# Two of the four weight loads of each expert group moved from SyncE's queue to GpSimd's

## The chip, the cores and the metric

One NeuronCore of a Trainium2 chip runs the whole program. The metric is the device time of one execution in microseconds (us); a kernel's time is the median of its runs. The engines are TensorE (PE: matmuls, and PEld for its weight loads), VectorE (DVE), ScalarE (ACT), GpSimd (POOL) and SyncE (SP). They run on their own and wait for one another by semaphores. Loads from the main memory (HBM) into the on-chip memory (SBUF) are issued by an engine into a queue, and 16 DMA engines carry them out. SyncE's loads go into what the profile calls the hardware queue (q1), GpSimd's into the software queue (q0).

## What is computed

One layer of a decoder for 256 prompt tokens and 8 x 4 sample tokens: a mixer with three kinds of heads, and behind it a mixture of 32 experts, which is the part that matters here. Each token takes the best of 4 expert groups and the best two of that group's 8 experts:

```python
def run(args):
    e, tok = args
    xb = x_pad[tok]
    return (jax.nn.silu(xb @ w_gate[e]) * (xb @ w_up[e])) @ w_down[e]
```

The model's width is 2048, an expert's inner width 512, all in float32. So each expert has three matrices of 4 MB, and the 32 experts together have 403 MB of weights, each read once.

## The kernel before

The mixer comes first and is not touched by the change. Behind it the experts are worked off in 8 steps (QUADS, the index `p`) of four experts (XQ, the index `x` from 0 to 3). Each expert has up to 32 token slots, so the slots of four experts fill the 128 partitions.

A step has six groups (GROUPS, the index `g`): the two halves of `w_gate`, the two of `w_up` and the two of `w_down`. A group has four units, one for each of the four experts; a unit is half a matrix, 2048 KB, as 128 rows of 16 KB, and is loaded by one DMA (`load_unit`, L727). The buffers hold seven units (`whole`, `group_unit`): x = 0 and 1 of all groups go around three of them, so that x = 0 of group G takes the place of x = 1 of group G-2, and x = 1 of G that of x = 0 of G-1; x = 2 and x = 3 have two each, for even and odd groups. So when PE has finished group G-1, four buffers come free together: for x = 1 of group G, and for x = 0, 2 and 3 of group G+1.

SyncE issues all these loads in one order (`ring_loads`, L742): x = 0, 2, 3, then a wait for PE's count of finished groups (`units_used`, or `yst_filled` behind a step's last group), then x = 1. One semaphore of three (`group_in[g % 3]`) counts the landings of a group, 16 for each unit. PE (`pair_pe`, L2417) waits ahead of each group until all four units have landed (L2426, L2476), multiplies them (64 matmuls, L2439 for gate and up, L2480 for down) and counts the group as finished. The selection of the next step's tokens and the adding of the results (L2398, L2414) run on PE between groups. The first step has loads of its own order (L760 to L794). In the last step the second half of the last unit comes in 16 pieces by columns (`load_last_columns`, L735).

GpSimd issues other loads earlier in the program: state matrices (L889, L899), memory values (L932) and pages of cached values (L929). After L951 it has nothing more to do.

Of the kernel before, what the change touches and what calls it, by code (L numbers as in the profile page):

```python
# [6 lines left out]
D = 2048  # L7
# [3 lines left out]
NB, NL = 8, 4  # L11
# [4 lines left out]
HF, HG, HM = 6, 6, 4  # L16
# [21 lines left out]
XQ = P // SLOTS  # L38
QUADS = NE // XQ
GROUPS = 6  # L40
FRONT = 4480
GPQ = GROUPS - 1
RING = 7
RING_DONE = [128 * QUADS] * 3 + [0] * 3


def build(nc, x_prompt, x_sample, cache_fox_k, cache_fox_v, cache_fox_logf, cache_mem_k, cache_mem_v,
# [15 lines left out]
    w_gate_r = w_gate_e[0].rearrange("e (q p k) n -> e q p k n", q=2, p=P)  # L63
    w_up_r = w_up_e[0].rearrange("e (q p k) n -> e q p k n", q=2, p=P)
    w_down_r = w_down_e[0].rearrange("e (q p k) n -> e q p k n", q=2, p=P)
    w_down_q = w_down_e[0].rearrange("e (q p) n -> e q p n", q=4)
# [9 lines left out]
    with ctx:  # L76
# [161 lines left out]
        def group_unit(g, x):  # L238
            if x < 2:
                return whole[(0, 1, 4)[(2 * g + x) % 3]]  # L240
            return whole[((2, 5), (3, 6))[x - 2][g % 2]]
# [175 lines left out]
        group_in = unit_in[0:3]  # L417
# [7 lines left out]
        units_used = sem("units_used")  # L425
# [13 lines left out]
        yst_filled = sem("yst_filled")  # L439
# [24 lines left out]
        s_loaded = [sem(f"s_loaded{n}") for n in range(2)]  # L464
# [23 lines left out]
        v_loaded = sem("v_loaded")  # L488
# [4 lines left out]
        q_set = sem("q_set")  # L493
        d_scored = sem("d_scored")
        v_in, V_IN0 = (v_loaded, s_loaded[0]), (0, 16 * HG // 2)
        mv_loaded, MV0 = s_loaded[1], 16 * HG // 2
        d_row, d_row_min, d_spread = lb_diff, lb_exp, ssq_clear
        mem1_rcp = gains_set
# [82 lines left out]
        def _(sp):  # L581
# [153 lines left out]
            def load_last_columns():  # L735
                for c in range(4):
                    cols = slice(c * 512, (c + 1) * 512)
                    for x in range(XQ):
                        sp.dma_start(group_unit(GROUPS - 1, x)[:, D + c * 512:D + (c + 1) * 512],
                                     w_down_q[(QUADS - 1) * XQ + x, 3, :, cols]).then_inc(last_in[c], 16)  # L740

            def ring_loads(p, last=False):  # L742
                for g in range(GROUPS):
                    for x in (0, 2, 3, 1):
                        if x == 1:
                            if g == 0:
                                sp.wait_ge(yst_filled, p * 4)
                            else:
                                sp.wait_ge(units_used, p * GPQ + g)
                        if last and g == GROUPS - 1:  # L750
                            load_last_unit(x)
                        else:
                            load_unit(p, g, x)
                if last:
                    load_last_columns()

            def load_first(g, x):
# [76 lines left out]
        def _(pool):  # L834
# [114 lines left out]

            pool.wait_ge(wo_filled, 9)  # L950
            pool.memset(h_scaled[:, 2, :], 0.0).then_inc(consts_set, 1)  # L951


        @block.scalar
# [879 lines left out]
        def _(pe):  # L1834
# [550 lines left out]
            for t, (t0, w) in enumerate(TILES):  # L2385
# [3 lines left out]
                last = pe.matmul(o, tri_le[0:w, 0:w], chosen[0:w, t, :], start=(t == 0), stop=True)  # L2389
# [13 lines left out]
            def scatter(p, parts, last_pair=False):  # L2403
                for n in parts:
# [6 lines left out]
                    if n >= 4:  # L2411
# [2 lines left out]
                    pe.matmul(PS[0:w, 2 + n % 4, :], gate_slot[:, t0:t0 + w], yslot[:, c * 512:(c + 1) * 512],  # L2414
                              start=True, stop=True).then_inc(part_filled, 1)

            def pair_pe(p, first=False, last_pair=False):  # L2417

                if not first:
                    pe.wait_ge(xg_drained, p * 4 + 4)  # L2420
                for which in range(2):
                    for q in range(2):
                        g = 2 * which + q
                        if first and g == 1:
                            gather(0, range(9, KC))
                        pe.wait_ge(group_in[g % 3], p * 128 + (64 * (g // 3) + 64))  # L2426
                        if first and g == 2:
                            pe.wait_ge(half_in, HALF_IN0 + 48)
                        for k in range(8):
                            kk = 8 * q + k  # L2430
                            if first and g == 0 and k == 4:
                                last.then_inc(half_used, 1)
                                gather(0, range(5, 9))
                            if first and which == 0 and k % 4 == 0:
                                pe.wait_ge(xg_drained, kk // 4 + 1)
                            for x in range(XQ):
                                wt = ahead if first and (g, x) == (1, 1) else group_unit(g, x)
                                wt = wt.rearrange("p (k n) -> p k n", n=FFW)
                                last = pe.matmul(PS[x * SLOTS:(x + 1) * SLOTS, which, :], xgT[:, kk, x * SLOTS:(x + 1) * SLOTS], wt[:, k, :],  # L2439
                                                 start=(kk == 0), stop=(kk == KC - 1))  # L2440
                        last.then_inc(units_used, 1)
                        if g == 0 and not first:
                            scatter(p - 1, range(NPART // 2, NPART))
                        if g == 2 and not last_pair:
                            pe.wait_ge(picked_set, p + 2)
                            if not first:
                                pe.wait_ge(part_added, p * NPART)
                            gather(p + 1, range(8))

                pe.wait_ge(pg_set, p + 1)  # L2450
                for t, (t0, w) in enumerate(TILES):
                    last = pe.matmul(PS[:, 7, t0:t0 + w], pick_gate[0:w, t, :, :].rearrange("p x s -> p (x s)"), ident[0:w, 0:w],
                                     start=True, stop=True)
                last.then_inc(g_filled, 1)
                if not last_pair:
                    gather(p + 1, range(8, 12))

                pe.wait_ge(pair_h, p + 1)
                if first:
                    pe.wait_ge(overflow_set, 1)  # L2460
                for k in range(FB):
                    if last_pair and k >= 2:
                        src = hS[:, k * P:(k + 1) * P]
                    else:
                        src = hS[:, :].rearrange("p (q f k) -> p q k f", q=2, k=2)[:, k // 2, k % 2, :]
                    last = pe.transpose(PS[:, 6, k * P:(k + 1) * P], src, ident[:, :])  # L2466
                last.then_inc(ph_filled, 1)
                if not last_pair:
                    gather(p + 1, range(12, KC))

                pe.wait_ge(pair_hT, p + 1)
                pe.wait_ge(g_copied, p + 1)
                for q in range(FB - 1 if last_pair else FB):
                    g = 4 + q // 2
                    if q % 2 == 0:
                        pe.wait_ge(group_in[g % 3], p * 128 + 128)  # L2476
                    for n in range(4):
                        for x in range(XQ):
                            wt = group_unit(g, x)[:, (q % 2) * D:(q % 2 + 1) * D]
                            last = pe.matmul(PS[x * SLOTS:(x + 1) * SLOTS, YB[n], :], hT[:, q, x * SLOTS:(x + 1) * SLOTS],  # L2480
                                             wt[:, n * 512:(n + 1) * 512], start=(q == 0), stop=(q == FB - 1))
                        if q == FB - 1:
                            last.then_inc(yst_filled, 1)
                        elif q == 1 and n == 3:
                            last.then_inc(units_used, 1)

                if last_pair:
                    for n in range(4):
                        pe.wait_ge(last_in[n], LAST_IN0[n] + 64)
                        for x in range(XQ):  # L2490
                            wt = group_unit(GROUPS - 1, x)[:, D:2 * D]
                            last = pe.matmul(PS[x * SLOTS:(x + 1) * SLOTS, YB[n], :], hT[:, FB - 1, x * SLOTS:(x + 1) * SLOTS],
                                             wt[:, n * 512:(n + 1) * 512], start=False, stop=True)
                        last.then_inc(yst_filled, 1)
                        if n:
                            scatter(p, range(3 * n - 3, 3 * n), True)
                    scatter(p, range(9, 12), True)
                else:
                    pe.wait_ge(xg_drained, p * 4 + 8)
                    scatter(p, range(NPART // 2))  # L2500
# [14 lines left out]
            with pe.If(n_past > 0):  # L2515
                for f, (t, c, m) in enumerate(HTF):
# [3 lines left out]
                    for a in range(m):  # L2520
                        last = pe.transpose(ht_out(f)[:, a, :], h_scaled[0:w, t, (c + a) * P:(c + a + 1) * P], ident[0:w, 0:w])
# [63 lines left out]
```

## Time and profile before

| | |
|---|---|
| median of 3 runs | 1785.23 us (1783.72 to 1787.71) |
| the profiled execution | 1790.77 us |
| its span, first to last instruction | 1789.1 us |
| PE busy | 1434.1 us (80%) |
| DVE, ACT, POOL busy | 473.3, 206.5, 83.3 us |
| moved by DMA | 555.31 MB, mean 310 GB/s |
| hardware queue, software queue | 517.75 MB, 36.54 MB |

The chain of work that ended last lies 64% of the span on PE and 29% on DMA. In that chain the reader goes back from the last instruction to what released it, and so on; a piece put down to a DMA reaches from its issue to its landing. "Landing" is the moment at which the load's semaphore is full. A packet is the piece of a load that a DMA engine moves in one go. The share of the DMA engines can come out a little over 1, since the time of a packet is counted in full where it starts.

### The profile page before, as it was taken

How to read it: one execution, taken by the hardware profiler on the slowest of the kernel's cores; microseconds unless marked ns; L12 is line 12 of the kernel's file. 1: busy time of each engine (PE TensorE's matmuls, PEld its weight loads, DVE VectorE, ACT ScalarE, POOL GpSimd, SP SyncE). 2: the span in 40 equal slices, each digit the busy share in tenths (PEclk: the TensorE clock that was granted, in tenths of full speed). 3: DMA queues.
4: the chain of work that ended last, by engine and by line, in shares of the span. 5: the costliest groups of instructions: out<-in, count | busy, mean ns of one | idle time of the engine just before them, and what ended most of it. 6: DMA issues, size and time to landing. Idle time of an engine off the chain costs nothing.

```text
span 1789.1 us, 22896 instructions
## 1 busy us (share of the span) xinstructions
PE 1434.1 (80%) x9330; PEld 798.3 (45%) x9330; DVE 473.3 (26%) x1217; ACT 206.5 (12%) x478; POOL 83.3 (5%) x147
## 2 busy tenths in 40 slices
PE   7999999999999999998767665866576567666646
PEld 6877777776777454455332231412223113122111
DVE  3106674552135666203002011011020110200201
ACT  3010101002332222113000000000000000000000
POOL 2000000220001322000000000000000000000000
PEclk9999999999999999998888888888888878878868
DMA  7643244342258999853899999999999999999996
GB/s 258 193 122 98 72 139 141 123 138 80 71 174 304 379 399 378 303 214 141 334 425 420 428 425 427 429 429 429 430 429 429 429 429 429 429 428 429 428 427 224
DMA packets 120617, 555.31 MB, mean 310 GB/s; under 512 B 11839, under 2 KB 65184, under 8 KB 94752
## 3 DMA queue, kind: packets, MB, share of 16 engines
q1 hardware_dynamic: 112080, 517.75, 72.4%
q0 software_dynamic: 8464, 36.54, 5.7%
q8 instruction: 51, 0.84, 0.2%
q14 instruction: 22, 0.18, 0.0%
HBM read 545.32 MB, written 8.72 MB: 310 GB/s over the span
## 4 chain that ended last, share of the span: by engine, by line
PE 64%; DMA 29%; DVE 3%; issue 1%; ACT 1%; SPq 1%; POOL 1%; DVEq 0%; POOLq 0%; ACTq 0%
PE PS L1859 22%; PE PS L2439 16%; DMA arena<-in_w_up_e_dram 9%; DMA arena<-in_w_down_e_dram 9%; DMA arena<-in_w_gate_e_dram 8%; PE PS L2480 7%; PE PS L2297 4%; DMA arena<-in_cache_fox_k_dram 2%; PE PS L2279 1%; PE PS L1913 1%; PE PS L2211 1%; PE PS L2398 1%; PE PS L2414 1%; PE PS L1847 1%; DVE arena L1537 1%
## 5 line engine op out<-in xcount | busy, mean ns | idle before, releaser
L2439 PE MATMUL PS<-arena 128*32 128x512 f32 x1792 | 291.5, 733 | 194.5 <-DMA arena<-in_w_up_e_dram 125.6
L1859 PE MATMUL PS<-arena 128*128 128x288 f32 (+1 forms) x1728 | 445.2, 406 | 1.0 <-ACT arena L996 0.5
L1859 PEld LDWEIGHTS PS<-arena 128*128 128x128 f32 x1728 | 320.8, 191 | 93.6 <-issue 20.9
L2439 PEld LDWEIGHTS PS<-arena 128*32 128x32 f32 x1792 | 70.4, 131 | 406.5 <-issue 195.1
L2480 PE MATMUL PS<-arena 128*32 128x512 f32 x872 | 136.8, 708 | 117.1 <-DMA arena<-in_w_down_e_dram 117.1
L2439 PE MATMUL PS<-front,arena 128*32 128x512 f32 x256 | 145.8, 735 | 0.0
L2480 PEld LDWEIGHTS PS<-arena 128*32 128x32 f32 x872 | 36.9, 127 | 210.8 <-issue 119.8
L1773 DVE TENSOR_TENSOR arena<-arena,PS 128x512 f32<-128x512 f32 x8 | 5.5, 687 | 401.8 <-PE PS L2439 401.8
L1783 DVE TENSOR_TENSOR arena<-arena,PS 128x512 f32<-128x512 f32 (+1 forms) x96 | 65.6, 683 | 157.9 <-PE PS L2414 157.9
L2398 PE MATMUL PS<-arena 128*128 128x128 f32 x768 | 94.3, 283 | 1.7 <-DVE arena L1747 1.7
L2398 PEld LDWEIGHTS PS<-arena 128*128 128x128 f32 x768 | 90.5, 197 | 9.7 <-issue 7.5
L2414 PE MATMUL PS<-arena 128*128 128x512 f32 (+1 forms) x192 | 90.1, 613 | 0.0
L2297 PE MATMUL PS<-arena 128*128 128x512 f32 x160 | 71.5, 599 | 0.0
L2480 PE MATMUL PS<-front,arena 128*32 128x512 f32 x120 | 70.6, 754 | 0.0
L1778 DVE COPY arena<-PS 128x512 f32<-128x512 f32 x14 | 9.7, 692 | 217.5 <-PE PS L2480 217.5
L2414 PEld LDWEIGHTS PS<-arena 128*128 128x128 f32 (+1 forms) x192 | 29.5, 165 | 60.0 <-issue 47.4
L2279 PE MATMUL PS<-arena 128*128 128x512 f32 x96 | 51.8, 626 | 0.0
L2297 PEld LDWEIGHTS PS<-arena 128*128 128x128 f32 x160 | 29.5, 190 | 33.4 <-issue 33.2
L1225 ACT ACTIVATE arena<-PS 128x512 f32<-128x512 f32 x8 | 4.8, 597 | 339.0 <-PE PS L2466 339.0
L1230 ACT ACTIVATE arena<-PS 128x512 f32<-128x512 f32 x18 | 10.7, 597 | 267.9 <-PE PS L2480 229.5
L1223 ACT ACTIVATE arena<-PS 128x512 f32<-128x512 f32 x8 | 4.8, 597 | 295.3 <-PE PS L2439 295.3
L1537 DVE STREAM_TRANSPOSE arena<-arena 128x768 f32<-128x768 f32 x40 | 37.6, 951 | 2.1 <-DMA arena<-in_cache_fox_k_dram 2.1
(365 smaller groups left out, 1291.6 us busy)
## 6 DMA issues: line engine op xcount, KB each, us to landing
arena<-in_w_gate_e_dram SPq DMA_DIRECT2D x56, 2048.0 KB, 15.0
arena<-in_w_up_e_dram SPq DMA_DIRECT2D x53, 2048.0 KB, 15.2
arena<-in_w_down_e_dram SPq DMA_DIRECT2D x53, 2048.0 KB, 15.3
arena<-in_cache_fox_v_dram POOLq DMA_DIRECT2D x64, 384.0 KB, 9.0
arena<-in_w_in_dram SPq DMA_DIRECT2D x6, 3072.0 KB, 10.8
front<-in_w_gate_e_dram SPq DMA_DIRECT2D x8, 2048.0 KB, 23.0
front<-in_w_up_e_dram SPq DMA_DIRECT2D x8, 2048.0 KB, 23.5
arena<-in_cache_fox_k_dram SPq DMA_DIRECT2D x40, 384.0 KB, 11.1
```

The costliest lines, as they stand in the source:

```text
L1537: dve.transpose(keysB[:, :, g, :], kpage[g].rearrange("p (n d) -> p n d", d=32)).then_inc(kt_dve, 1)
L1783: dve.tensor_tensor(o, o, PS[0:w, 2 + n % 4, :], ALU.add).then_inc(part_added, 1)
L1847: last = pe.transpose(fill_out(f, w)[:, a, :], src[0:w, (c + a) * P:(c + a + 1) * P], ident[0:w, 0:w])
L1859: last = pe.matmul(PS[0:m, bank, 0:w], wt[:, k, c:c + m], rhs[:, k, :], start=(k == 0), stop=(k == KC - 1))
L1913: pe.matmul(PS[:, 6 + j % 2, 0:rhs.shape[1]], ones[:, :], rhs, start=True, stop=True).then_inc(intra_filled, 1)
L2211: pe.matmul(PS[strip(s), 4, 0:256], q_diag[:, 32 * m - 16 * e:32 * m - 16 * e + 32], keysB[:, m, :, :].rearrange("p g k -> p (g k)"), star ...
L2279: last = pe.matmul(PS[:, 2, :], cat[:, 6 + k, t * P:(t + 1) * P], wo_hgrn[n % 2][:, k, :], start=(k == 0), stop=(k == HG - 1))
L2297: last = pe.matmul(PS[:, t, :], cat[:, WO_K[k], t * P:(t + 1) * P], wo_row(n, k), start=(k == 0), stop=(k == HF + HM - 1))
L2398: last = pe.matmul(o, h_scaled[:, t, c * P:(c + 1) * P], pick_tok[:, t, :, :].rearrange("p x s -> p (x s)"), start=(t == 0), stop=(t == 2))
L2414: pe.matmul(PS[0:w, 2 + n % 4, :], gate_slot[:, t0:t0 + w], yslot[:, c * 512:(c + 1) * 512], start=True, stop=True).then_inc(part_filled, 1)
L2439: last = pe.matmul(PS[x * SLOTS:(x + 1) * SLOTS, which, :], xgT[:, kk, x * SLOTS:(x + 1) * SLOTS], wt[:, k, :], start=(kk == 0), stop=(kk ...
L2480: last = pe.matmul(PS[x * SLOTS:(x + 1) * SLOTS, YB[n], :], hT[:, q, x * SLOTS:(x + 1) * SLOTS], wt[:, n * 512:(n + 1) * 512], start=(q == ...
```

## The change

From the second step on, the units x = 1 and x = 3 are issued by GpSimd (`odd_loads`) and count on semaphores of their own (`odd_in`, three that earlier parts have used, with their end counts as a base); x = 0 and x = 2 stay with SyncE. SyncE now waits once in each group, ahead of x = 0, for the finishing of the group two back; GpSimd waits ahead of x = 1 for the group before, at the place where SyncE waited. PE waits for both semaphores (`unit_wait`). The first step and the column pieces of the last one stay with SyncE; the first half of the last units of x = 1 and 3 goes to GpSimd.

```diff
-RING_DONE = [128 * QUADS] * 3 + [0] * 3
+RING_DONE = [128 + 64 * (QUADS - 1)] * 3 + [0] * 3
...
+        odd_in, ODD_IN0 = (v_loaded, s_loaded[0], s_loaded[1]), (64 * NB, 16 * HG // 2 + 64 * NB, 16 * HG // 2 + 16 * NB)
...
             def ring_loads(p, last=False):
                 for g in range(GROUPS):
-                    for x in (0, 2, 3, 1):
-                        if x == 1:
-                            if g == 0:
-                                sp.wait_ge(yst_filled, p * 4)
-                            else:
-                                sp.wait_ge(units_used, p * GPQ + g)
+                    if g == 1:
+                        sp.wait_ge(yst_filled, p * 4)
+                    else:
+                        sp.wait_ge(units_used, p * GPQ + max(g - 1, 0))
+                    for x in (0, 2):
                         if last and g == GROUPS - 1:
                             load_last_unit(x)
                         else:
                             load_unit(p, g, x)
                 if last:
+                    sp.wait_ge(units_used, QUADS * GPQ)
                     load_last_columns()
...
+            def odd_loads(p, last=False):
+                for g in range(GROUPS):
+                    for x in (3, 1):
+                        if x == 1:
+                            if g == 0:
+                                pool.wait_ge(yst_filled, p * 4)
+                            else:
+                                pool.wait_ge(units_used, p * GPQ + g)
+                        if last and g == GROUPS - 1:
+                            pool.dma_start(group_unit(GROUPS - 1, x)[:, 0:D], w_down_q[(QUADS - 1) * XQ + x, 2]).then_inc(odd_in[2], 16)
+                        else:
+                            src = (w_gate_r, w_up_r, w_down_r)[g // 2]
+                            pool.dma_start(group_unit(g, x).rearrange("p (k n) -> p k n", n=src.shape[4]),
+                                           src[p * XQ + x, g % 2]).then_inc(odd_in[g % 3], 16)
+
+            pool.wait_ge(units_used, GPQ)
+            for p in range(1, QUADS):
+                odd_loads(p, p == QUADS - 1)
...
+            def unit_wait(p, g, first):
+                if first:
+                    pe.wait_ge(group_in[g % 3], 64 * (g // 3) + 64)
+                else:
+                    pe.wait_ge(group_in[g % 3], p * 64 + (64 + 32 * (g // 3) + 32))
+                    pe.wait_ge(odd_in[g % 3], p * 64 + (ODD_IN0[g % 3] + 32 * (g // 3) - 32))
...
-                        pe.wait_ge(group_in[g % 3], p * 128 + (64 * (g // 3) + 64))
+                        unit_wait(p, g, first)
...
-                        pe.wait_ge(group_in[g % 3], p * 128 + 128)
+                        unit_wait(p, g, first)
```

## Rows read from the trace of the kernel before

**Rows 1.** The page's slices (40 equal ones, DMA busy in tenths) and its queues (packets, MB, share).
```profile
DMA  7643244342258999853899999999999999999996
...
q0 software_dynamic: 8464, 36.54, 5.7%
```

**Rows 2.** Stretches of 100 us: length, busy us (instructions) by engine, clock, DMA share, GB/s.
```profile
1100.00:1200.00 100.00, 66.16 (x454) 26.14 (x446) 8.77 (x13) 3.97 (x6) 0.00 (x0) 0.81 1.01 428
...
1500.00:1600.00 100.00, 66.27 (x434) 25.05 (x433) 13.96 (x25) 3.97 (x6) 0.00 (x0) 0.81 1.01 429
```

**Rows 3.** DMA queues between 1000 and 1600 us: packets, MB, share of 16 engines.
```profile
q1 hardware_dynamic: 17640, 256.97, 100.6%
```

**Rows 4.** Chain of waits, 1000 to 1200 us: start, length, what (ten such pairs).
```profile
1000.60 8.72 PE PS L2439 x64
...
1009.34 10.77 DMA arena<-in_w_up_e_dram
1020.10 0.04 issue
1020.15 9.18 PE PS L2439 x64
...
1040.27 0.14 issue
...
1166.39 10.73 DMA arena<-in_w_down_e_dram
...
1177.16 9.18 PE PS L2480 x64
```

**Rows 5.** SyncE's queue in order of time: start, us, what; issues within a stretch merged.
```profile
1009.34 0.33 SPq L729 DMA_DIRECT2D arena<-in_w_up_e_dram  x1
1009.77 20.86 SPq L729 DMA_DIRECT2D arena<-in_w_down_e_dram  x6
```

**Rows 6.** DMA between 600 and 601, 640 and 680, 591.38 and 595.38 us.
```profile
q0 software_dynamic: 58, 0.24, 59.7%
q1 hardware_dynamic: 62, 0.17, 43.5%
...
DMA packets 5063, 15.97 MB, mean 399 GB/s; under 512 B 571, under 2 KB 571, under 8 KB 5058
...
DMA packets 613, 1.59 MB, mean 399 GB/s; under 512 B 61, under 2 KB 61, under 8 KB 613
```

**Rows 7.** GpSimd's issues at 715.63 and 595.38 us; DMA from there to 717.03 and 599.38.
```profile
715.63 0.71 POOL L932 DMA_DIRECT2D arena<-in_cache_mem_v_dram  x1 [10.33 <-PE PS L2261]
...
DMA packets 0, 0.00 MB, mean 0 GB/s; under 512 B 0, under 2 KB 0, under 8 KB 0
...
arena<-in_cache_mem_v_dram POOLq DMA_DIRECT2D x1, 512.0 KB, 4.2
...
595.38 0.71 POOL L932 DMA_DIRECT2D arena<-in_cache_mem_v_dram  x1 [14.58 <-PE PS L2261]
...
q1 hardware_dynamic: 654, 1.58, 102.7%
...
arena<-in_cache_mem_v_dram POOLq DMA_DIRECT2D x1, 512.0 KB, 7.7
```

**Rows 8.** DMA issues of the whole span: count, KB each, median us from issue to landing.
```profile
arena<-in_state_hgrn_dram POOLq DMA_DIRECT2D x6, 512.0 KB, 4.8
...
out_dram<-arena SPq DMA_DIRECT2D x8, 256.0 KB, 2.4
...
out_dram<-arena POOLq DMA_DIRECT2D x6, 64.0 KB, 2.1
```

**Rows 9.** GpSimd in order of time from 721 us to the end.
```profile
808.10 1.80 POOL L951 MEMSET arena<- 128x2048 f32 x1 [87.11 <-PE PS L2297]
```

**Rows 10.** Chain of waits at the end: start, length, what.
```profile
1753.47 0.33 SPq L733
...
1753.84 0.43 SPq L739
```

## The prediction

> **What bounds the kernel now.** I read the page's slices first, then the stretches of 100 us, then the chain of waits, then SyncE's queue. The slices show the DMA share at its top digit for the whole second half, and the software queue with only 36.5 MB, all of it earlier [rows 1]. In the stretches from 1000 to 1600 us, which belong to the expert steps, the DMA share is 1.01 at 428 to 429 GB/s, PE is busy for about 67 of 100 us and POOL for none [rows 2]; the hardware queue alone carries this traffic [rows 3]. So the weights bound this stretch by their bytes. A unit (one expert's half matrix, 2048 KB = 2.097 MB) takes 2.097 MB / 428 GB/s = 4.9 us, and a group of four 19.6 us. The chain has this period: PE multiplies a group for about 9 us, then waits for one DMA for about 10.7 us [rows 4]. Over the ten groups between 1000 and 1200 us the PE pieces have a mean of 9.1 us and the DMA pieces of 10.4 us; with some 0.1 us of issue that is again 19.6 us.
>
> The DMA piece has to be seen for what it is. Each begins where PE ends a group: that frees the buffer for x = 1 of the group after it, and SyncE issues that load in the same instant and then x = 0, 2 and 3 of the group behind [rows 5]. So the unit that lets PE start group G is the last of G to be issued, and it lands 10.4 us after its issue in the mean, although 4.9 us would do alone: the other 5.5 us are the rest of x = 0, 2, 3 of G, still in the ring. This backlog is the cover. While PE multiplies for 9.1 us, three units (14.7 us) are queued, so the engines never run empty, and the order of the one ring puts the unit that PE waits for ahead of everything that belongs to the next group.
>
> **The change part by part.** SyncE loses 84 issues (seven steps, six groups, two units), 0.33 us each [rows 5]. They cost nothing now, as the DMA work already queued hides them; nothing is gained. The bytes are the same. GpSimd has nothing else to do: its last work ends at 810 us [rows 9], and the changed steps come later. Its own waits are on the counts that SyncE waited on, and behind a waiting x = 1 there is only x = 3 of the next group, whose buffer comes free at the same count. SyncE's new wait ahead of x = 0 asks for the group two back, which is again the event at which it issued x = 0 before. PE waits for a second semaphore in each group; a satisfied wait is one of the pieces of 0.04 to 0.14 us between the larger ones of the chain [rows 4], under 2 us for 42 groups if all of it showed (I take none).
>
> What changes is the order. When PE ends group G-1, SyncE now issues x = 0 and 2 of group G+1, and GpSimd issues x = 1 of G and then x = 3 of G+1. The deciding unit no longer stands ahead of the next group's units: it stands in another ring and shares the engines with them. How two rings share is seen earlier in the trace, where the value pages come by the software queue and the key pages by the hardware queue: in 1 us, 58 packets of the one and 62 of the other, packet for packet [rows 6]. Those packets differ in size; a unit's rows are the same size in both rings, so I take half each. The deciding unit then moves its 2.097 MB at 214 GB/s, in 9.8 us, and since SyncE has two units queued against GpSimd's one, it does not become quicker before it is done.
>
> Then the start-up. GpSimd's ring holds x = 3 of group G while PE multiplies; at half the rate it lasts 9.8 us from the landing before, PE takes 9.1, so 0.7 us is left when the new load is issued. The start-up of a software load is longer than that. I bound it by loads of GpSimd that found their ring empty, as time from issue to landing less the time of the bytes:
> - 64 KB written out, 2.1 us - 0.15 = 1.95 us [rows 8] (lower end)
> - 512 KB of memory values onto idle engines, 4.2 us - 524 KB / 428 GB/s (1.2) = 3.0 us; no packet at all moved in the first 1.4 us [rows 7]
> - 512 KB of states, 4.8 - 1.2 = 3.6 us [rows 8]
> - 512 KB of memory values onto engines that the hardware queue kept full: 7.7 us; for 4.0 us no software packet [rows 7], then 0.24 MB per us beside the other ring [rows 6], 2.2 us for the bytes: 5.5 us (upper end)
>
> I take 3.0 us. In the forecast below the engines have work for 19.6 us of each period and are idle for the rest, just before PE ends, so a new load finds them empty or nearly so; and of the rows that found them so, this one has the same direction (memory to SBUF) and all partitions with the fewest pieces.
>
> The period of a group: 9.1 (PE) + 0.1 (issue) + 3.0 (start-up) + 9.8 (half rate) = 22.0 us, against 19.6. There are 7 steps x 6 groups = 42: 42 x 2.4 = 101 us. With 1.95 it is 20.95, or +57 us; with 5.5 it is 24.5, or +206 us. It breaks even at a start-up of 0.6 us, less than any row.
>
> The Trainium skill (DMA: Bandwidth & Descriptors, Anatomy of one DMA — SWDGE (gpsimd) path) gives a software DMA 2.0 us plus its bytes; with 2.0 for the start-up the period would be an estimated 21.0 us and the sum +59 us. The rows with 512 KB are above it.
>
> The tail. At 1753.5 us SyncE issues the last x = 1 half and then the 16 column pieces, one after another, with their backpressure [rows 10]. After the change GpSimd issues that half and the columns begin 0.33 us earlier, beside it. The bytes that PE waits for last are the same columns; I count +-1 us, so nothing.
>
> The first step is untouched. The sum stands on the profiled execution: 1790.8 us (span 1789.1) + 101 = 1892. The median of the runs is 5.5 us (0.3%) lower, so 1785.2 + 101 = **1886 us**, with 1842 to 1991 as its own range.
>
> **The rivals.**
> *No change (1785).* The engines stay full, because what one ring doesn't use the other does, and 555 MB are 555 MB. For it: the share of 1.01 [rows 2]. The Trainium skill's rule (DMA: Bandwidth & Descriptors, Issuing engines are not separate DMA queues) says this too: another issuing engine saves only sequencer time. Against it: the queue is only as deep as the buffers, seven units, and these come free only when PE ends a group. If PE starts late, the next loads start late. It would need the 0.6 us.
>
> *Faster (1775).* Two rings fill the gaps between one ring's packets. Place: the 42 groups, 823 us of transfers at 428 GB/s. Price: if the rate rose by 1.2%, to 433, 10 us come off. It decides only if the start-up is under 0.6 us, so that both rings stay filled. Against it: in the stretch with both rings in use the rate is 399 GB/s, and in a stretch just before a software load, with the hardware ring alone, 399 as well [rows 6]; the mix gains nothing.
>
> *The deciding unit comes behind SyncE's two (2041).* SyncE's loads start first; if an engine takes in the whole ring ahead, or cuts the software rows into smaller packets, x = 1 waits for both: 1.8 us (a 256 KB store of SyncE lands in 2.4, 0.6 of it bytes [rows 8]) + 3 x 4.9 + 9.2 = 25.7 us, +6.1 x 42 = 256 us. For it: 4.0 us without a software packet while the other ring was full [rows 7]. Against it: the counts of 58 and 62 once both run.
>
> *The change doesn't do what it says*: GpSimd would have to issue late. It waits for nothing but the counts, so I give this no chance of its own.
>
> **How the numbers follow.** Forecast 0.74, no change 0.12, behind SyncE's units 0.10, faster 0.04. The range of 8 in 10 runs from 1783, just under no change, to 1993, just over the forecast's upper end; it leaves out the 0.04 and the 0.10. About 0.2% (3.6 us) is what a measurement can tell here. Faster by more 0.04, within 0.12, slower by more 0.84.
>
> **What would show it.** In the profile after: the period in the chain about 22 us instead of 19.6, the DMA pieces near 13 us and put down to loads of GpSimd's line; a rate near 8.39 MB / 22 us = 381 GB/s and a share near 0.9; software and hardware packets near equal in the steps; PE's pieces still 9.1 us. The half share is wrong if the software queue's packets stand in another ratio while both have work. The start-up is wrong if the DMA pieces are not 12 to 15 us. If the rate stays at 428 the whole argument is wrong. If PE's own pieces lengthen, a term is missing.

## The result and the profile after

The changed kernel takes 1973.2 us (median of 4 runs, 1968.7 to 1976.1), the kernel before 1785.9 in the same comparison: a ratio of 1.104, 95% interval 1.102 to 1.107. That is 187 us slower. The prediction was 1886 us, with a range from 1783 to 1993: the sign and the place were right, the size was a little over half. The profiled execution took 1972.2 us (span 1970.3).

First the slices (40 equal ones, DMA busy in tenths) and the two queues of the whole span, the answer to [rows 1]:

```profile
DMA  8544324422599978289887888888888888888886
...
q1 hardware_dynamic: 99984, 343.68, 46.4%
q0 software_dynamic: 20560, 210.61, 25.8%
```

The same 555 MB are moved. The software queue now has 211 MB of them instead of 37, and the second half of the slices stands at 8 where it stood at 9. The stretches say how much that is (columns as in [rows 2]):

```profile
1100.00:1200.00 100.00, 54.97 (x354) 20.53 (x353) 10.29 (x20) 0.60 (x1) 4.19 (x8) 0.74 0.83 341
1500.00:1600.00 100.00, 49.47 (x320) 13.27 (x316) 10.89 (x20) 3.08 (x4) 4.20 (x8) 0.75 0.86 354
```

The DMA share has fallen from 1.01 to between 0.83 and 0.86, the rate from 428 to between 341 and 354 GB/s, and PE's busy time in 100 us from 66 to between 49 and 55. Both are idle more: PE and the DMA engines wait for each other by turns. The chain of waits shows the period (start, length, what), the answer to [rows 4]:

```profile
1307.34 8.68 PE PS L2466 x64
1316.02 0.28 issue
1316.31 15.09 DMA arena<-in_w_up_e_dram
1331.39 0.04 issue
1331.44 8.58 PE PS L2466 x64
1340.02 0.28 issue
1340.30 14.92 DMA arena<-in_w_down_e_dram
```

From one PE piece to the next it is 1331.44 - 1307.34 = 24.1 us instead of 19.6. Over 39 groups from 950 us on the period has a mean of 24.1 us, PE's pieces one of 8.8 and the DMA pieces one of 15.0 us. The excess of 4.5 us times 42 groups is 187 us (24.08 less the 19.62 of 40 groups before): the whole result.

What happens in one such period is seen around 1098 us, where PE ends a group at 1097.68. SyncE's and GpSimd's issues in order of time:

```profile
1097.83 0.85 SPq L730 DMA_DIRECT2D arena<-in_w_gate_e_dram  x2
...
1097.96 0.53 POOL L966 DMA_DIRECT2D arena<-in_w_gate_e_dram  x1 [23.09 <-PE PS L2507]
1098.48 0.53 POOL L966 DMA_DIRECT2D front<-in_w_gate_e_dram  x1
```

And the DMA in three stretches: from GpSimd's issue on for 4.2 us, for 4 us from 1102.6 (packets, MB, share by queue), and ahead of PE's next end, from 1120.6 to 1123.7:

```profile
DMA packets 68, 1.11 MB, mean 263 GB/s; under 512 B 0, under 2 KB 0, under 8 KB 0
...
q1 hardware_dynamic: 68, 1.11, 83.8%
...
q1 hardware_dynamic: 52, 0.85, 50.6%
q0 software_dynamic: 52, 0.85, 50.3%
...
DMA packets 0, 0.00 MB, mean 0 GB/s; under 512 B 0, under 2 KB 0, under 8 KB 0
```

Three things are to be read there. Both engines issue within 0.3 us of PE's end. For 4.2 us from GpSimd's issue on only the hardware queue moves, 68 packets: those are SyncE's loads for the next group, and the unit that PE waits for hasn't begun. Its first packet moves 4.6 us after the issue here, and 4.4 us after it in the mean of 40 groups. Then both move in step, 52 packets each in 4 us: the half share. And from 1120.6 on nothing moves until PE has ended at 1123.47: by the code, all seven buffers are full or in use.

### The profile page after: what moved, and what is told of

The parts are those of the page before. It is cut to its first block, busy times and chain, and to the rows that moved or that the text cites. A ratio compares the mean times of both kernels' runs of the same rounds, so it can differ in the third digit from the quotient of the medians.

```text
span 1970.3 us, 22841 instructions
## 1 busy us (share of the span) xinstructions
PE 1413.4 (72%) x9330; PEld 790.3 (40%) x9330; DVE 473.3 (24%) x1217; ACT 206.4 (10%) x478; POOL 127.2 (6%) x231
## 3 DMA queue, kind: packets, MB, share of 16 engines
HBM read 545.32 MB, written 8.72 MB: 281 GB/s over the span
## 4 chain that ended last, share of the span: by engine, by line
PE 55%; DMA 37%; DVE 3%; issue 3%; ACT 1%; POOL 1%; SPq 0%; DVEq 0%; POOLq 0%; ACTq 0%
PE PS L1879 19%; PE PS L2466 14%; DMA arena<-in_w_up_e_dram 12%; DMA arena<-in_w_down_e_dram 11%; DMA arena<-in_w_gate_e_dram 11%; PE PS L2507 7%; PE PS L2317 4%; DMA arena<-in_cache_fox_k_dram 3%; PE PS L1933 1%; PE PS L2299 1%; PE PS L2231 1%; PE PS L2418 1%; PE PS L2434 1%; PE PS L1867 1%; DVE arena L1462 1%
## 5 line engine op out<-in xcount | busy, mean ns | idle before, releaser
L2466 PE MATMUL PS<-arena 128*32 128x512 f32 x1792 | 277.1, 702 | 334.3 <-DMA arena<-in_w_up_e_dram 195.2
L2466 PEld LDWEIGHTS PS<-arena 128*32 128x32 f32 x1792 | 68.4, 127 | 534.0 <-issue 232.2
L2507 PE MATMUL PS<-arena 128*32 128x512 f32 x872 | 137.4, 716 | 180.8 <-DMA arena<-in_w_down_e_dram 180.8
L2507 PEld LDWEIGHTS PS<-arena 128*32 128x32 f32 x872 | 34.2, 129 | 277.8 <-DMA arena<-in_w_down_e_dram 166.4
L2466 PE MATMUL PS<-front,arena 128*32 128x512 f32 x256 | 138.3, 702 | 0.0
L2507 PE MATMUL PS<-front,arena 128*32 128x512 f32 x120 | 66.7, 718 | 0.0
L966 POOL DMA_DIRECT2D arena<-in_w_gate_e_dram x21 | 11.1, 529 | 443.6 <-PE PS L2507 281.6
## 6 DMA issues: line engine op xcount, KB each, us to landing
arena<-in_w_up_e_dram SPq DMA_DIRECT2D x32, 2048.0 KB, 12.7
```

## The experiments

Two theories stood against each other after the result. Mine: x = 1 has lost its place ahead of the next group's units, and the software queue's start-up behind SyncE's loads comes on top. Rivals: the software queue, or a second queue as such, lowers the rate; or a software load of these rows needs its 4.4 us to start whatever else is there.

**Only one unit moved.** Each kernel leaves three units with SyncE. The first moves the unit that PE waits for, the second one of the others.

```diff
--- only_x1 against the changed kernel
-                    for x in (0, 2):
+                    for x in (0, 2, 3):
...
-                    for x in (3, 1):
+                    for x in (1,):
```

> Only the deciding unit x = 1 goes to GpSimd, x = 0, 2 and 3 stay with SyncE: a quarter of the bytes by the software queue instead of half. Theory (place and start-up of the deciding unit): the same start-up of 5.1 us and the same half share, period 24 us, 1973 us (1955 to 1990). Rival (the loss goes with the bytes in the software queue): about half of the loss, near 1880 us.

```diff
--- only_x3 against the kernel before
-                    for x in (0, 2, 3, 1):
+                    for x in (0, 2, 1):
...
 (GpSimd, odd_loads)
+                    if g == 1:
+                        pool.wait_ge(yst_filled, p * 4)
+                    else:
+                        pool.wait_ge(units_used, p * GPQ + max(g - 1, 0))
+                    for x in (3,):
```

> Only x = 3 goes to GpSimd, the deciding x = 1 stays with SyncE ahead of x = 0 and 2 of the group after: again a quarter of the bytes by the software queue. Theory (the deciding unit): period 19.6 to 19.8 us, 1786 to 1795 us. Rival (the loss goes with the bytes in the software queue): near 1880 us.

With x = 1 alone moved it is 1961.5 us (ratio 1.097, 1.095 to 1.099), with x = 3 alone 1866.8 (1.042, 1.035 to 1.048). The bytes in the software queue are the same in both, a quarter. So the loss doesn't go with the bytes; x = 1 alone costs 173 us, nearly as much as the whole change. Its period is 24.0 us and its DMA pieces look like those of the whole change (chain of only_x1):

```profile
1235.04 0.28 issue
1235.32 14.71 DMA arena<-in_w_gate_e_dram
1250.03 0.04 issue
1250.08 8.88 PE PS L2466 x64
1258.96 0.28 issue
1259.24 14.63 DMA arena<-in_w_gate_e_dram
```

But my number for x = 3 was wrong: 1866.8 us is not 1786 to 1795.

**The engines change places.** As many bytes by each queue as in the changed kernel, but SyncE has x = 3 and x = 1, and GpSimd x = 0 and 2, each with the waits that belong to these units.

```diff
 (SyncE, ring_loads)
-                    for x in (0, 2):
+                    for x in (3, 1):
+                        if x == 1:
+                            if g == 0:
+                                sp.wait_ge(yst_filled, p * 4)
+                            else:
+                                sp.wait_ge(units_used, p * GPQ + g)
...
 (GpSimd, odd_loads)
-                    for x in (3, 1):
...
+                    for x in (0, 2):
```

> The two engines change places: SyncE issues x = 3 and x = 1 (the unit that PE waits for), GpSimd x = 0 and 2 of the group after. As many bytes as in the changed kernel go by the software queue. Theory (the deciding unit lost its place ahead of the next group's units, and its start-up behind them is what is paid): SyncE's x = 1 starts about 1 us after PE's end and runs alone until the software loads start some 4.7 us after it, so it lands about 8 us after its issue, under the 10.4 us of before; the bytes bound again, period 19.6 us, 1786 us (1780 to 1795). Rival (two rings, or the software queue's share of the bytes, lower the rate of the engines): period about 24 us, near 1973 us.

Measured 1866.8 us (ratio 1.043, 1.039 to 1.048): 106 us better than the change, so the queue that x = 1 stands in matters, but again 78 us slower than before. Both misses can be read from one cause. The chain of only_x3 alternates between short and long DMA pieces:

```profile
1212.22 9.87 DMA arena<-in_w_gate_e_dram
1222.09 0.12 issue
1222.22 8.48 PE PS L2465 x64
...
1230.85 12.65 DMA arena<-in_w_gate_e_dram
1243.50 0.12 issue
1243.62 9.72 PE PS L2465 x64
...
1253.35 10.00 DMA arena<-in_w_up_e_dram
...
1273.51 13.81 DMA arena<-in_w_up_e_dram
```

And in its DMA from 1216 to 1226 us, around the landing at 1222, the queues move half and half; the software queue's 128 packets (2.10 MB) are one unit, x = 3 of the group that PE doesn't need yet:

```profile
q1 hardware_dynamic: 149, 2.18, 50.9%
q0 software_dynamic: 128, 2.10, 48.9%
```

Around PE's end at 1253.33, from 1252.6 to 1254.0 us, next to nothing moves:

```profile
DMA packets 19, 0.05 MB, mean 35 GB/s; under 512 B 16, under 2 KB 16, under 8 KB 16
```

I had looked at x = 1 alone, and left out that what moves for the next group meanwhile is no longer queued when PE starts. Before, at that moment three units (14.7 us) are still to come, and PE's 9.1 us and the start-up of the next load hide behind them. If one unit has moved early there are two, 9.8 us, which just covers PE and not the start-up; the engines run dry. (Between 950 and 1745 us of the kernel before there is no moment without a weight packet, between 950 and 1800 us there are 20 us of them in only_x3 and 13 in swap.) That amended theory I call **cover**: a unit moved ahead of the deciding one is paid for as soon as less than PE's time and one start-up is left behind it. For these two kernels it is an account made after their results; the last two kernels below test it.

**One queue, one unit ahead.** This takes the software queue out. It is the kernel before, in which x = 0 of group G+1 is issued ahead of x = 1 of group G instead of behind it.

```diff
--- one_ahead against the kernel before
-                    for x in (0, 2, 3, 1):
...
+                    load(0)
+                    if g == 0:
+                        load_unit(p - 1, GROUPS - 1, 1)
+                    else:
+                        load_unit(p, g - 1, 1)
+                    load(2)
+                    load(3)
```

> The kernel of before with one queue, in which the deciding unit x = 1 is put behind one unit of the next group (x = 0): no software queue in the expert steps, only the order changes by one place. Theory (the place of the deciding unit): it lands 4.9 us later than the 10.4 us of before, period 9.1 + 0.1 + 15.3 = 24.5 us at most, 1960 to 1990 us, as much as the whole change. Rival (the order doesn't matter as long as the same bytes are queued): 1786 us.

Measured 1884.5 us (ratio 1.054, 1.052 to 1.056), period 21.9 us, no packet of the software queue in the steps. So the order alone costs 97 us. My number had the same error as above: I added 4.9 us to the 10.4 of before, of which 5.5 were backlog, and the unit that is moved ahead is no longer in that backlog. From PE's end to the landing it is 12.3 us in the period shown; with two units of 4.9 us to move in it, 2.5 us are left for the start-up of a drained hardware queue, and 2.8 us in the mean of 39 groups:

```profile
1228.87 8.98 PE PS L2443 x64
...
1237.87 0.33 SPq L729
...
1238.39 11.78 DMA arena<-in_w_gate_e_dram
1250.17 0.04 issue
1250.21 8.55 PE PS L2443 x64
```

**A second hardware queue.** ScalarE issues x = 1 and 3 at the same events.

```diff
+            def odd_after(p, g):
+                if g == GROUPS - 1:
+                    act.wait_ge(yst_filled, p * 4 + 4)
+                else:
+                    act.wait_ge(units_used, p * GPQ + g + 1)
+                for d, x in ((1, 1), (2, 3)):
+                    odd_load(p + (g + d) // GROUPS, (g + d) % GROUPS, x)
```

> As the changed kernel, but x = 1 and 3 are issued by ScalarE into a hardware queue of its own instead of by GpSimd; order, waits and shares are the same, only the start-up of the second queue is another. ScalarE's steps are written out instead of looped. Theory (half share and start-up): 8.7 (PE) + 0.1 + 9.8 (half rate) + about 1.3 of start-up as SyncE's loads show = 19.9 us, near 1800 us (1786 to 1825): the order alone costs little, the software queue's start-up most. Rival (two queues sharing the engines, or the lost order, is the whole loss): near 1973 us.

Measured 1886.9 us (ratio 1.056, 1.054 to 1.057), period 22.0 us: neither of the two numbers. It is the time of one_ahead, though here the deciding unit moves at half rate beside others and there at full rate behind one unit. In both 9.8 us of transfers lie between PE's end and the landing, and in both a hardware queue has to start. The software queue's part is therefore what is left: 187 - 99 = 88 us, 2.1 us a group. The DMA pieces say much the same: 12.7 us in the mean against the change's 15.0.

**SyncE later.** The changed kernel, with SyncE's issues held back until GpSimd has issued its two and made four small fills.

```diff
 (SyncE, ring_loads)
+                    sp.wait_ge(consts_set, N_CONSTS + 1 + 4 * ((p - 1) * GROUPS + g))
                     for x in (0, 2):
 (GpSimd)
...
+            def late_mark(k):
+                for n in range(4):
+                    pool.memset(front[:, FRONT - 384:FRONT], 0.0).then_inc(consts_set, 1)
+                    pool.wait_ge(consts_set, N_CONSTS + 1 + 4 * k - 3 + n)
...
                     for x in (3, 1):
+                        if x == 1 and (p, g) != (1, 0):
+                            late_mark((p - 1) * GROUPS + g)
```

> As the changed kernel, but SyncE issues x = 0 and 2 only after GpSimd has issued x = 1 and x = 3 and made four small fills, some 3 us later. SyncE's steps are written out instead of looped. Theory (the 4.4 us from GpSimd's issue to its first packet come from SyncE's two loads, which reach the engines 0.7 us after that issue and are ahead): the first software packet comes 1.4 to 2.4 us after the issue, the deciding unit has the engines to itself at first, the period is 19.6 to 20.5 us, 1786 to 1825 us. Rival (a software load of such rows takes 4.4 us to start whatever else is there): the period stays at 23 to 23.5 us, near 1955 us.

Measured 1829.1 us (ratio 1.025, 1.019 to 1.031), 4 us over the expected range: 144 us of the 187 are gone by issuing the other half later. One issue of GpSimd in order of time:

```profile
1216.78 0.53 POOL L974 DMA_DIRECT2D arena<-in_w_gate_e_dram  x1 [17.32 <-PE PS L2474]
```

The DMA from there for 1.42 us, and in the 1 us after that:

```profile
DMA packets 37, 0.61 MB, mean 427 GB/s; under 512 B 0, under 2 KB 0, under 8 KB 0
...
q1 hardware_dynamic: 37, 0.61, 100.2%
...
q0 software_dynamic: 16, 0.26, 78.5%
```

The first software packet moves 1.5 us after the issue, about as onto the idle engines in [rows 7] (1.4 us), and not after 4.4. The rival of an intrinsic 4.4 us falls: it gave 1955. But this group is one of the quick ones, and what it lacks is not only SyncE's two fresh loads. In 37 of 40 groups of late GpSimd's queue was empty at the issue. In 19 of them the first software packet came after 1.2 us, with at most 28 hardware packets moved in between; in the other 18 after 1.5 to 3.7 us, with 37 to 98 packets of SyncE's *earlier* loads ahead of it. So what is left of SyncE's older loads holds a software load back too.

**SyncE after the landing.** Here SyncE waits until x = 1 of group G has landed, and issues x = 0 and 2 of group G+1 only then. Both x = 1 and x = 3 stay in the software queue. This and the next kernel test the amended theory with numbers that it gives ahead of the run.

```diff
+                    if (p, g) != (1, 0):
+                        q, h = (p, g - 1) if g else (p - 1, GROUPS - 1)
+                        sp.wait_ge(odd_in[h % 3], q * 64 + (ODD_IN0[h % 3] + 32 * (h // 3) - 32))
                     for x in (0, 2):
```

> As the changed kernel, both x = 1 and x = 3 by the software queue, but SyncE issues x = 0 and 2 of the next group only when x = 1 of this group has landed: the order of before is back, the queues are not. SyncE's steps are written out. Theory (cover): when PE starts a group, three units of the next are still to move, 14.7 us, against 9.1 us of PE and 2.2 us until the first software packet as the kernel 'late' showed it; the engines stay full, period 19.6 us, 1786 to 1800 us. Rival (a deciding unit in the software queue costs its start-up in every group, wherever the others are): at least 2 us per group as against before, 1870 us or more.

Measured 1792.6 us (median of 10 runs; ratio 1.0022, 1.0007 to 1.0037), within its 1786 to 1800. In its chain the DMA pieces are those of before:

```profile
1218.16 9.25 PE PS L2469 x64
1227.40 0.28 issue
1227.69 9.99 DMA arena<-in_w_up_e_dram
1237.68 0.04 issue
1237.73 9.70 PE PS L2469 x64
```

And in the stretch from 1300 to 1500 us (columns as in [rows 2]) the rate is full:

```profile
1300.00:1500.00 200.00, 136.18 (x888) 48.40 (x882) 25.06 (x45) 7.05 (x10) 10.48 (x20) 0.81 1.01 429
```

Half of the bytes go by the software queue, the deciding unit among them, two queues are in use, and 181 of the 187 us are back: neither the queue nor the sharing is a loss by itself.

Nor is a late start. GpSimd issues x = 1 at 1207.69 us, 9 us after SyncE's last issue, and for 2.31 us from there no packet of it moves, only packets of SyncE's older loads:

```profile
q1 hardware_dynamic: 65, 1.05, 106.3%
```

In the mean of 40 groups the first software packet comes 3.0 us after the issue (1.2 to 3.8), later than the 2.2 us that I had put in. It costs next to nothing, because the engines have units to move meanwhile that PE will need: that is the cover.

**One queue, two units ahead.**

```diff
--- two_ahead against one_ahead
                     load(0)
+                    load(2)
                     if g == 0:
...
-                    load(2)
                     load(3)
```

> One queue as before, but the deciding unit x = 1 is put behind two units of the next group (x = 0 and 2) instead of one; no software queue. Theory (every unit that is moved ahead of the deciding one costs its 4.9 us once the cover is used up): 9.1 + 0.1 + 2.4 (start-up of a drained queue, from the kernel with one ahead) + 3 x 4.9 = 26.3 us, +6.7 x 42 = 281 us, near 2068 us (2030 to 2090). Rival (the loss of the kernel with one ahead has another cause than the unit in front): about that kernel's 1885 us again.

Measured 2107.2 us (ratio 1.178, 1.176 to 1.180). The expected 2068 is missed by 39 us, the range by 17, in the direction of the theory; the rival's 1885 is out. The period has a mean of 27.3 us instead of 26.3:

```profile
1229.66 0.33 SPq L729
...
1230.09 0.38 SPq L729
...
1230.56 16.62 DMA arena<-in_w_down_e_dram
...
1247.31 9.71 PE PS L2484 x64
```

The DMA piece of 16.6 us and some 0.8 us of issue ahead of it come to 17.4 (17.1 expected), and PE's piece is 9.7 us where I took 9.1: these two make up most of the miss.

## Why the prediction was right in its direction and too small

- *What bounds the kernel*: right. The deciding unit and its cover were the thing to look at, and landed and two_ahead show both ends of it.
- *The half share*: right. It was read off as 58 against 62 packets in [rows 6], and in the steps it is 52 against 52. What I took from it, that x = 1 needs 9.8 us once both run, holds: from its first packet to the end of its last it is 9.6 us (mean of 40 groups).
- *The start-up*: this is the term that was mis-sized. "I take 3.0 us", between 1.95 and 5.5. The DMA pieces of 15.0 us less the 9.8 give 5.2, of which 4.4 lie ahead of the first software packet. The reason given for 3.0 was that the engines are idle just before PE ends. They are (no packet from 1120.6 on), and yet that was the wrong row to choose by: PE's end starts SyncE's two loads too, and the first hardware packets move about 1.0 us after PE's end, the first software packets 4.7 us after it (means of 40 groups). (The 0.7 us of x = 3 that the prediction still saw in GpSimd's queue don't agree with those idle engines, and were not there: the queue had been empty for 2.1 us, the median of 40 groups.) The row that was nearest is the second one of [rows 7], the upper end of the prediction's bounds, 4.0 us without a software packet beside a filled hardware queue, and with its 5.5 us the sum was 1991. late shows it from the other side: where few of SyncE's packets were left to move, the first software packet came after 1.2 us, close to the 1.4 of the idle row. By the prediction's own sign for this term, DMA pieces of 12 to 15 us, the 15.0 lie on the edge.
- *The issue*: 0.1 us was taken; GpSimd's wake-up alone is 0.28 us in each chain piece. *PE*: 9.1 was taken, 8.8 measured. These two nearly cancel, by luck: 8.8 + 0.3 + 5.2 + 9.8 = 24.1 against the 22.0 of the sum.
- *No change* was the rival to fear, because what one ring doesn't use the other does. It failed as I had put it, as the queue is only as deep as the buffers; but that it can hold is shown by landed.
- *Behind SyncE's two*: in part true. The deciding unit doesn't wait for both whole units, but for what SyncE's loads move in their first 3.7 us (71 to 83 packets, 1.2 to 1.4 MB of their 4.2); with the half share after it the time came out between that rival's 2041 and the forecast.
- *The break-even* of 0.6 us was not tested by a start-up near it; what the runs show is that a shorter start-up than the software queue's still costs: act_queue, with that of a hardware queue, is slower by 99 us.
- *The Trainium skill's* 2.0 us of a software DMA (DMA: Bandwidth & Descriptors, Anatomy of one DMA — SWDGE (gpsimd) path) would have given +59 us. The measured 5.2 differs from it, and the measurement decides; the page doesn't say what other loads shared the engines when its figure was taken. Its rule that another issuing engine only saves sequencer time (Issuing engines are not separate DMA queues) holds here in the rate, as landed shows with 429 GB/s, but the order between the loads is lost, and the two kernels that lose it without the software queue are slower by 97 and 99 us.
- *A reading*: the stretches from 1000 to 1600 us run at 426 to 429 GB/s, not 428 to 429 (1000 to 1100 us has 426); nothing hangs on it.

What stays open: why the hardware queue's packets go first, and what ends it. In the change 71 to 83 of them, of 16 KB (1.2 to 1.4 MB), move ahead of the first software packet, which comes 3.5 to 4.0 us after the first of them. In late and landed it is what was left of SyncE's older loads, at most 98 packets (1.6 MB) and at most 3.8 us from the issue. In [rows 7] it is 654 small packets (1.6 MB) in 4.0 us. So it isn't a fixed number of packets; a limit by time, of 3.5 to 4.0 us, would fit all of these, but no run here was made for it. Nor is the rest of late (41 us) taken apart by a run; its chain has 0.5 us more of issue a group than the kernel before and DMA pieces 0.4 us longer.

## What to carry to other kernels

When a stream is bound by bytes, the order of the queue is a resource: find the load that the bottleneck engine waits for, and count what moves between its issue and its landing that isn't needed yet. Each such unit also leaves the cover for the next start-up, so a loss can begin with the first one (one_ahead) and then grow by a full unit each (two_ahead). Splitting a stream over two queues gives up that order unless the less urgent half is issued later (landed), and a start-up has to be read from a row with the same loads beside it, not from one whose engines were in the same state a moment before.

## What the runs showed of the hardware that I had not expected

- Engines that were idle until PE ends (for 1.8 us in the mean of the change's 40 groups) are no help to a software load if a hardware load is issued with it: 4.4 us from issue to first packet, against 1.2 us in those groups of late where the other queue was at work but nearly empty.
- Older hardware loads hold it back too: up to 3.7 us in late and 3.8 in landed, with up to 98 hardware packets moved in that time.
- GpSimd's issue follows PE's end by 0.28 us in the change (0.55 in late), SyncE's by 0.02 to 0.15.
- PE's 64 matmuls of a group have means from 8.8 us (the change) over 9.1 (before) to 9.8 (two_ahead), with no change of theirs. In two_ahead the granted clock over such a piece is 0.72 to 0.73 of full speed, so some of each piece runs at the lower of the two levels (1.2 and 2.4 GHz). The length goes with that clock in all three: 9.81 us at 0.72 and 8.72 at 0.81 before, 10.07 at 0.70 and 9.01 at 0.79 in the change, 9.81 at 0.72 in two_ahead. Length times clock is 7.05 to 7.12 us in all five, so the clock is the whole difference. The wait ahead of the piece, 15, 10.5 and 17 us, doesn't order the three.
